# Bf16 copies in DRAM of six experts' weights, made in attention, and two weight loads issued after the last slot scatters

### Which function is being tuned?

```python
def memory_cross_attention(xn, mn, w_xq, w_xkv, w_xo):
    q = (xn @ w_xq).reshape(B, S, XATTN_HEADS, XATTN_HEAD_DIM)
    k, v = jnp.split(mn @ w_xkv, 2, axis=-1)
    scores = jnp.einsum('bshd,bmhd->bhsm', q, k).astype(jnp.float32) * (XATTN_HEAD_DIM ** -0.5)
    p = jax.nn.softmax(scores, axis=-1).astype(v.dtype)
    return jnp.einsum('bhsm,bmhd->bshd', p, v).reshape(B, S, XATTN_DIM) @ w_xo

def hierarchical_moe(xn, w_rg, b_rg, w_re, b_re, w1, w3, w2):
    # top-1 group, top-2 experts in it; tokens sorted by expert, blocks of one expert each
    ...
    def block_ffn(args):
        tok, e = args
        xb = xt[tok]
        hb = jax.nn.silu(xb @ w1[e]) * (xb @ w3[e])
        return hb @ w2[e]
    ...
    y = jnp.einsum('nk,nkd->nd', gate.astype(xt.dtype), y_assign)
```

### What was edited?

After the last load of `Wkv`, POOL issues 18 DRAM-to-DRAM transfers that write the three matrices of experts 5, 9, 13, 17, 21 and 25 as bf16 into a new DRAM tensor `web`. The ring load of those six experts is then one transfer of 128 rows of 3 x 4096 bf16 values from `web`, without a cast, in place of three casting ones. The load of block 1, which stood before the last 16 slot scatters, and that of block 2, too, are issued after them.

```diff
--- before.py
+++ after.py
@@ -26,6 +26,7 @@
 FAR = 65536
 EPS = 1e-6
 NSB = 3
+CAST_AHEAD = (5, 9, 13, 17, 21, 25)
 GROUPS = {"k0": 1024, "k1": 1536, "q0": 0, "q1": 512, "v0": 2048, "v1": 2560, "o0": 3072, "o1": 3584, "u0": 4104,
           "u1": 4616, "sv0": 5128, "sv1": 5640, "ga0": 6152, "ga1": 6664, "gb0": 7176, "gb1": 7688, "out0": 0, "out1": 512}
 GNUM = {g: n for n, g in enumerate(GROUPS)}
@@ -79,6 +80,7 @@
     wst = nc.dram_tensor("wst", [18, 128, 8, 512], BF16, kind="Internal").ap()
     xn3d = nc.dram_tensor("xn3d", [NCH * 128, D], BF16, kind="Internal").ap()
     obuf = nc.dram_tensor("obuf", [2 * NCH * 128, D], F32, kind="Internal").ap()
+    web = nc.dram_tensor("web", [len(CAST_AHEAD) * 128, 3 * 4096], BF16, kind="Internal").ap()
     tab = nc.dram_tensor("tab", [128 * NE * 16, 2], I32, kind="Internal").ap()
     tab_rows = tab.rearrange("(p n) r -> p (n r)", p=128)
     tab_pairs = tab.rearrange("(n t) r -> n (t r)", t=2)
@@ -289,6 +291,9 @@
             seq = ([((e + 0.5) / NE, e) for e in range(NE)]
                    + [(0.14 + 0.85 * (j + 0.5) / NOV, NE + j) for j in range(NOV)])
             seq = [blk for place, blk in sorted(seq)]
+
+            def landed(n):
+                return sum(16 if seq[m] in CAST_AHEAD else 48 for m in range(n % 4, n + 1, 4))
 
 
         phase_done, h_mul, xTb_rdy, ein_v, PT_rdy, gif_ps, dg_rdy = (
@@ -848,7 +853,7 @@
 
             def up(n):
                 pe.wait_ge(xbT_rdy, 2 * n + 2)
-                pe.wait_ge(gath_in[n % 4], 48 * (n // 4 + 1))
+                pe.wait_ge(gath_in[n % 4], landed(n))
                 for q in range(2):
                     if n:
                         pe.wait_ge(hg_rdy, 2 * (n - 1) + q + 1)
@@ -2062,12 +2067,18 @@
             pool.wait_ge(x1_st[1], 16 * 16)
             barrier(pool, 0)
 
+            pool.wait_ge(wst_in, 16 * 18)
             pool.dma_start(out=Wxq[:], in_=w_xq_d.rearrange("(k p) n -> p k n", p=128)).then_inc(wkv_in, 16)
             pool.dma_start(out=Wxo[:], in_=w_xo_d.rearrange("(k p) n -> p k n", p=128)).then_inc(wkv_in, 16)
             for g in range(4):
                 if g:
                     pool.wait_ge(kv_mm, 2 * g)
                 pool.dma_start(out=Wkv[:], in_=w_xkv_v[:, :, g * 512:(g + 1) * 512]).then_inc(kvw_in, 16)
+            for k, e in enumerate(CAST_AHEAD):
+                for m in range(3):
+                    pool.dma_start(out=web[k * 128:(k + 1) * 128, m * 4096:(m + 1) * 4096],
+                                   in_=we_d[m][e * 128:(e + 1) * 128, :]).then_inc(wst_in, 16)
+
             def scatter_slots(g):
                 pool.wait_ge(picked_v, 9 + g + 1)
                 for c in range(4 * g, 4 * g + 4):
@@ -2084,6 +2095,12 @@
             def load_weights(n):
                 if n >= 4:
                     pool.wait_ge(dn_ps, 4 * (n - 3))
+                if seq[n] in CAST_AHEAD:
+                    pool.wait_ge(wst_in, 16 * 18 + 48 * len(CAST_AHEAD))
+                    k = CAST_AHEAD.index(seq[n])
+                    pool.dma_start(out=wring[n % 4][:].rearrange("p m f -> p (m f)"),
+                                   in_=web[k * 128:(k + 1) * 128, :]).then_inc(gath_in[n % 4], 16)
+                    return
                 for m in range(3):
                     if seq[n] < NE:
                         pool.dma_start(out=wtile(n, m),
@@ -2144,12 +2161,12 @@
                     scatter_slots(1)
                     pool.wait_ge(sc_ps, 4 * NP)
                     load_weights(0)
-                    pool.wait_ge(pv_ps, 4 * NP)
-                    load_weights(1)
+            scatter_slots(2)
+            scatter_slots(3)
+            pool.wait_ge(pv_ps, 4 * NP)
+            load_weights(1)
             pool.wait_ge(xo_ps, 4 * NP)
             load_weights(2)
-            scatter_slots(2)
-            scatter_slots(3)
             pool.wait_ge(lg_v, NP)
             pool.wait_ge(tab_io, 32)
             for i in range(4):
```

### What did one profiled run look like?

How to read it: one execution, slowest core, us unless ns; L and a number is a source line. 1 busy time by engine, 2 the same in 40 slices (tenths; PEclk the granted TensorE clock), 3 DMA queues, 4 the chain that set the end, 5 groups by cost and what they waited for, 6 DMA issues and landing times.

```text
span 2844.2 us, 42681 instructions; the slowest of 8 cores (2789.5 to 2844.2 us)
## 1 busy us (share of the span) xinstructions
PE 1963.9 (69%) x12518; PEld 1161.9 (41%) x12696; DVE 1212.1 (43%) x2518; ACT 1136.1 (40%) x2042; POOL 800.2 (28%) x999
## 2 busy tenths in 40 slices
PE   1368878787877677687786138983287887878860
PEld 0134444344333233233333017762265555555640
DVE  0255656566577267357455005665011111111127
ACT  1266666666544444343442116541122222222223
POOL 3043333332212321321122000024244444344410
PEclk9688989898998899898898569896698998999985
DMA  8975656524322521522432750007498988988959
GB/s 180 186 145 129 139 123 133 131 90 167 126 90 86 144 105 61 144 107 75 119 106 59 156 141 16 16 16 125 73 174 149 170 163 151 177 171 166 173 153 315
DMA packets 130032, 366.23 MB, mean 129 GB/s; under 512 B 34441, under 2 KB 57353, under 8 KB 107792
## 3 DMA queue, kind: packets, MB, share of 16 engines
q0 software_dynamic: 75552, 165.85, 34.0%
q1 hardware_dynamic: 45040, 164.09, 18.4%
q10 hardware_dynamic: 9216, 33.56, 3.5%
HBM read 567.83 MB, written 98.07 MB: 234 GB/s over the span
## 4 chain that ended last, share of the span: by engine, by line
PE 37%; DMA 24%; DVE 16%; issue 12%; ACT 4%; another core or an unknown queue 3%; POOL 2%; DVEq 1%; SPq 0%; ACTq 0%; POOLq 0%
DMA obuf<-s_ob,s_slots 10%; PE bank L510 9%; PE bank L490 6%; DVE s_cacc L1471 6%; PE bank L860 6%; PE bank L873 4%; DMA s_xTs<-xT_seq 3%; DMA x1s<-s_x1o 3%; PE bank L773 2%; PE bank L723 2%; DMA tab<-s_rec,s_desti 2%; POOL s_xTb L1991 2%; DVE s_Cm L1489 1%; DMA s_Wkv<-w_xkv 1%
## 5 line engine op out<-in xcount | busy, mean ns | idle before, releaser
L510 PE MATMUL bank<-s_wsb,s_xTb 128*128 128x512 bf16 x1492 | 360.5, 392 | 31.2 <-DMA s_wsb<-wst 15.9
L1471 DVE SCALAR_TENSOR_TENSOR s_cacc<-s_pre,s_convw,s_cacc 128x512 f32<-128x512 f32 x480 | 359.9, 750 | 35.1 <-DVE s_cacc L1471 0.9
L860 PE MATMUL bank<-s_xbT,s_wring 128*128 128x256 bf16 x3008 | 339.5, 274 | 2.3 <-ACT s_xbT L1284 1.5
L860 PEld LDWEIGHTS bank<-s_xbT,s_wring 128*128 128x128 bf16 x3008 | 295.7, 98 | 49.1 <-issue 4.1
L873 PE MATMUL bank<-s_wring,s_hgT 128*128 128x512 bf16 x705 | 205.0, 442 | 91.9 <-DVE s_hgT L1918 72.6
L1927 DVE COPY s_ob<-bank 128x512 f32<-128x512 f32 x94 | 65.0, 692 | 435.0 <-DMA obuf<-s_ob,s_slots 251.3
L1991 POOL TENSOR_SCALAR s_xTb<-s_xTs,s_gmix 128x512 bf16<-128x512 f32 x128 | 199.8, 1562 | 131.5 <-DMA s_xTs<-xT_seq 130.9
L510 PEld LDWEIGHTS bank<-s_wsb,s_xTb 128*128 128x128 bf16 x1536 | 147.6, 100 | 202.2 <-issue 52.7
L1461 DVE TENSOR_TENSOR s_pre<-bank,s_rbc 128x512 f32<-128x512 f32 x160 | 110.2, 689 | 269.1 <-PE bank L490 225.1
L510 PE MATMUL bank<-s_Wv,s_xTb 128*128 128x512 bf16 x747 | 188.2, 393 | 36.6 <-ACT s_vw L980 35.2
L958 ACT ACTIVATE s_cacc<-s_pre,s_convb,s_convw 128x512 f32<-128x512 f32 x160 | 129.7, 810 | 195.3 <-DVE s_pre L1461 195.1
(11 more groups left out here) (277 smaller groups left out, 3277.0 us busy)
## 6 DMA issues: line engine op xcount, KB each, us to landing
s_wsb<-wst SPq DMA_DIRECT2D x74, 1024.0 KB, 5.0
s_xt<-xseq ACTq DMA_DIRECT2D x64, 512.0 KB, 4.4
s_xTs<-xT_seq SPq DMA_DIRECT2D x128, 256.0 KB, 3.7
s_wring<-w1r POOLq DMA_DIRECT2D x32, 1024.0 KB
s_wring<-w3r POOLq DMA_DIRECT2D x32, 1024.0 KB
s_wring<-w2r POOLq DMA_DIRECT2D x32, 1024.0 KB
wst<-w_in POOLq DMA_DIRECT2D x16, 1024.0 KB, 12.4
s_wring<-obuf SPq DMA_DIRECT2D x16, 1024.0 KB, 13.7
```

The source lines that it names most:

```text
L510: ins = pe.matmul(bk[:], lhsT=xin(s)[:, kc, c * 128:(c + 1) * 128], rhs=w[:, kc, off:off + 512], start=kc == 0, stop=kc == 7)
L860: ins = pe.matmul(banks[2 * q + m][:, i * CAP:(i + 1) * CAP], lhsT=w[:, kc, fc * 128:(fc + 1) * 128], rhs=xbT[n % 2][:, kc, :], start=kc = ...
L1471: dve.scalar_tensor_tensor(out=cacc[n % 4][:], in0=pre[n % 4][:, j:j + 512], scalar=convw[:, ci, j:j + 1], in1=cacc[n % 4][:], op0=ALU.mul ...
```

### How fast was the old version?

| | |
|---|---|
| time, median of 3 runs | 2842.57 us (2833.47 to 2914.35) |
| the profiled execution | 2845.27 us, span of its slowest core (core 2) 2844.2 us |
| spans of the 8 cores | 2789.5 to 2844.2 us |
| mean granted TensorE clock | 0.863 |
| busy share: PE, DVE, ACT, POOL | 69%, 43%, 40%, 28% |
| software queue q0 | 165.85 MB, packets take 34.0% of 16 engines' span |
| hardware queue q1 | 164.09 MB, 18.4% |
| chain, largest DMA item | obuf<-s_ob,s_slots 10% of the span |

### Did it help?

The kernel now needs 0.61% less time.

The changed kernel takes 2830.57 us (median of 20 runs, 2799.59 to 2938.92) where the kernel before takes 2835.06 us (median of 20). The ratio is 0.9939, with a 95% interval of 0.991 to 0.9967: about 17 us faster. The profiled execution took 2810.51 us, its slowest core (core 4) 2809.4 us.

What follows compares the result with a forecast made beforehand. The prediction took the queue and the matmuls as both nearly full in the expert stage. From 2842.6 us it took 30 for shorter loads, added 2 for GpSimd and the queue, took 2 for moved loads: about 2812 us, range 2782 to 2846.

Steps and rivals of the forecast that it cites:

- Eight us less per load: Expert stage, six weight loads: about 18 us each with the cast, 10 us without, so about 50 us for six.
- Only 30 of 50 us regained, since TensorE becomes the limit: Expert stage: six shorter loads save about 50 us, but TensorE would limit part of it, so about 30 us counted.
- Its wait for its own activation: Expert stage: 50 to 60 us of TensorE's 131 us idle put down to down projections depending on their block's activation.
- The copies: 110 us of queue time in attention: Attention: 18 transfers of 1.05 MB, some 110 us of queue time, over before the first slot scatters; 2 us added.
- The feared descriptor backlog: Attention: 18 queued transfers fill the descriptor ring and GpSimd stands in its issue while attention waits for its casts.
- The moved loads: 0 to 3 us: Before the expert stage: scatters drain first, but row gathers wait behind two 18 us loads; gain 0 to 3 us.
- The strongest way to a slower time: Attention and first scatters: full ring stalls GpSimd, late copies delay scatters; 40 us against 30 gained, 2855 us; no separate chance.

### Why was the prediction right, and where its terms were off?

**The outcome.** The forecast was 2812 us from 2842.6 us, 1.1% faster and within 2%; measured were 0.61% (interval 0.33% to 0.9%). The direction holds, the size was somewhat over half (17 us for 30 us).

**The main cause.** Six expert weight loads read bf16 copies, 3.1 MB where they read 6.3 MB of float32, on the one queue that paces the expert stage. A load costs 8.5 us of the 16 DMA engines where it cost 18.2 us. On core 1 the queue's packets in this stage fall from 603 to 546 us, and the stage falls from 709 to 662 us on the mean core. With the copies kept in float32 (same order, same merged transfers) a load took 18.1 us again and the stage 701 us. So it is not the merged transfer. That it is the source bytes and not the cast is read from the rates: float32 loads without a cast cost some 3 us per MB read on a hardware queue, the casting loads 2.9 us. The casting load moves 6.29 MB in 18.2 us, 346 GB/s read, the plain one 3.15 MB in 8.5 us, 370 GB/s: both read at nearly one rate. The Trainium skill, page "HBM Reference", section Specifications (TRN2), gives about 358 GB/s as the effective rate of a core; these two rates lie 3% on either side of it, so the traces agree.

**Eight us less per load.** The prediction took 18 us for a casting load from the software queue's mean rate of 172 GB/s and 10 us for a plain one from the hardware queue's mean of 314 GB/s, and so a saving of about 50 us. It was 9.7 us each, 58 us in all. The term was close, and somewhat small. There was luck in it: both means mix many kinds of transfers (on core 1 the software queue's packets of 1 KB cost 7.1 us per MB), and that of the software queue happened to equal the rate of the casting loads.

**Only 30 of 50 us regained, since TensorE becomes the limit.** The size fits the mean core: 2807.8 us before, 2779.0 us after (not measured side by side), 29 us less. The reason given is not what the traces show. TensorE still stood idle for about 87 of 662 us of the stage on the mean core, about 120 of 709 us before. Its wait for its own activation, which the prediction put at 50 to 60 us, was 56 us before and 45 us after; the wait for token rows behind the weights fell from 45 to 22 us. The stage itself gave more than 30 us (38 to 47 us), and one part of that was not in the sum: with fewer waits the granted clock in the stage rose from 0.92 to 0.95 on core 3, and TensorE's busy time fell by 16 us beside 50 us less idle time. Some 5 us of it went in longer stretches ahead of the stage.

**What the sum left out: the cores do not gain alike.** The metric is the slowest core. The cores of die 0 (cores 0 to 3) gained 43 us (2805.0 to 2762.1 us), those of die 1 (cores 4 to 7) only 15 us (2810.6 to 2795.9 us), and in all 12 runs behind these means the slowest core was one of die 1. The slowest core falls by only 13 us in them (2827.9 to 2814.6 us); the measured ratio, against other runs of the kernel before, gives 17 us. The input has two sequences, one on each die. With the sequences exchanged, on another chip, die 0 was the slower one (2790.4 us for 2752.8 us), which by itself fits either the data or the die. The record favours the die: on that same chip, with the sequences in their first places and the weight loads of blocks 1 and 2 behind the row gathers, die 0 was again the slower one (2777.0 us for 2756.6 us). In all eight profiled executions the die with the longer expert stage is the one on whose cores ACT stands idle for 15 to 69 us where nothing on the core is found that it waits for, and at most 1.0 us on the other. TensorE waits for ACT's copies of the results in turn, 15 to 27 us on each core of die 1 after the change and under 1 us on die 0. What ACT waits for there is open, and so is why the change widens the gap (5.6 us apart before, 34 us after). No kernel was run with both placements of the sequences on one chip, so a part of the data is not excluded.

**The copies: 110 us of queue time in attention, nearly free.** They took about 180 us. The step took the casting rate of 172 GB/s written for granted, but these transfers also write to DRAM: 37.7 MB read and 18.9 MB written in 180 us are 315 GB/s together, not far below the read rates above. Copies kept in float32, with 75.5 MB read and written in all, took 239 and 259 us on two cores, 316 and 292 GB/s. There was room for it on core 4 (landed at 1863 us, first scatter at 1873 us). Made and never used, the copies gave a ratio of 0.9987 (0.9953 to 1.0022). The feared descriptor backlog did not occur: 18 issues took POOL 0.5 us each, back to back.

**The moved loads: 0 to 3 us.** Right, for the reason given. The slot table is complete earlier, but the row gathers queue behind two weight loads and land 25.8 us after issue where it was 2.1 us. Alone the moved loads gave 1.0016 (0.9976 to 1.0055). The Trainium skill, page "DMA: Bandwidth & Descriptors", section "Two DMAs through the same engine are not ordered", says that within one queue of one engine descriptors start in order but are pipelined; the start in order is what these landings show. With the loads put behind the gathers the rows landed in 4.1 us, the stage began 39 us earlier and was 38 us longer: the end of the stage is set by the work that has to pass the queue, not by when its first block starts. The slowest core was nevertheless 19.5 us faster than with the whole change and the sequences exchanged, on the same chip, and the mean core 5 us; why the two dies came closer is not shown.

**The strongest way to a slower time** (a full ring stalls POOL, late copies delay the scatters) had its condition half met: the copies took 70 us longer than forecast, and were still in time, by 4 to 10 us over the eight cores.

### What carries over to other kernels?

Where a stage is paced by one DMA queue, count the bytes on the wider side of a casting load: a copy in the narrow type, made while the DMA engines are idle, removes half of that load from the paced stage. An earlier start of the stage, with the same work still to pass the queue, removed nothing from the mean core's path to the end of the stage (750.6 us for 750.9 us). Price DRAM-to-DRAM copies by bytes read plus bytes written, and check that they end before the next transfer of their queue. Where the metric is the slowest of several cores, look at each die by itself: a gain that is uneven over the dies counts only as far as the least favoured one. And before an uneven gain is put down to the data, exchange the data on the same chip.

### What did the hardware show that was not expected?

A casting DMA costs by its source: 5.8 us per MB written from float32, 2.7 us per MB from bf16, and merging three transfers of 8 KB rows into one of 24 KB rows did not change the figure for float32 (18.1 us against 18.2 us). DMA engines full for 180 us beside attention's matmuls slowed these by no more than 3 to 5 us of 268 us, which is within what two executions without copies differ by. A table read of 64 KB on the hardware queue took 12.9 to 24.0 us over the cores beside weight loads of the software queue, 1.9 to 3.3 us in the kernel before, and 1.7 to 5.9 us with those loads put behind the row gathers. In every profiled execution the cores of exactly one die had 15 to 69 us of idle time of ACT that the profile puts down to nothing on the core, die 1 in the four runs on one chip and die 0 in the two on another.
